# Feed-forward nets: one 512-column product of the high weights with both halves of the rows, summed by VectorE

**Trace summary.** The page is one execution under the profiler, slowest core; times in us unless marked ns, Lnnn a source line. Parts: engine busy times, 40 slices in busy tenths (PEclk is TensorE's granted clock), DMA queues, the critical chain, the costliest instruction groups (busy, mean ns, idle before and its releaser), DMA issues.

```text
span 2398.9 us, 34233 instructions
## 1 busy us (share of the span) xinstructions
PE 1921.8 (80%) x12667; PEld 1366.8 (57%) x12667; DVE 969.2 (40%) x1348; ACT 696.0 (29%) x963; POOL 40.6 (2%) x68
## 2 busy tenths in 40 slices
PE   6996655655555555565899999899989999989998
PEld 4774111211111111111799877799879988778997
DVE  3474000000000000000676576666656666666665
ACT  4331000000000000000444455444444444544443
POOL 0000000000000000000000000000000000000000
PEclk9997778778787778778999999999999999999999
DMA  9767999999999999999556553355535565344561
GB/s 370 251 241 331 429 428 429 428 428 429 428 428 428 428 428 428 428 428 410 181 199 217 163 157 123 122 176 196 189 107 182 186 203 176 124 136 150 171 208 55
DMA packets 174825, 660.85 MB, mean 275 GB/s; under 512 B 10053, under 2 KB 108142, under 8 KB 143734
## 3 DMA queue, kind: packets, MB, share of 16 engines
q1 hardware_dynamic: 171980, 654.12, 70.4%
q10 hardware_dynamic: 2376, 3.03, 0.6%
q0 software_dynamic: 352, 2.11, 0.2%
HBM read 656.60 MB, written 2.64 MB: 275 GB/s over the span
## 4 chain that ended last, share of the span: by engine, by line
issue 77%; PE 17%; DVE 3%; ACT 1%; POOL 1%; DMA 1%; POOLq 0%; ACTq 0%; DVEq 0%; PEldq 0%; PEld 0%
PE PS L1862 12%; PE PS L1577 2%; DVE units L205 1%; DVE arena L205 1%; DMA ring<-in_w_ada 1%; PE PS L1546 1%; ACT units L205 0%; POOL arena L604 0%; PE PS L1643 0%; PE PS L1661 0%; DVE hn L205 0%; POOLq L603 0%; POOLq L629 0%; DVE x L205 0%; DVE hT_split L205 0%
## 5 line engine op out<-in xcount | busy, mean ns | idle before, releaser
L205 DVE TENSOR_TENSOR units<-ring,units 128x1024 fp32r<-128x1024 f32 (+2 forms) x416 | 505.7, 1216 | 206.7 <-ACT units L205 172.1
L205 ACT ACTIVATE units<-ring 128x1024 fp32r<-128x1024 f32 (+2 forms) x416 | 438.0, 1053 | 482.7 <-PE PS L1862 447.4
L1862 PE MATMUL PS<-hT_split,units 128*128 128x256 f32 x4416 | 554.9, 286 | 10.0 <-DVE hT_split L205 8.4
L1862 PEld LDWEIGHTS PS<-hT_split,units 128*128 128x128 f32 x4416 | 547.8, 194 | 20.5 <-DVE hT_split L205 11.3
L205 DVE SCALAR_TENSOR_TENSOR arena<-arena,PS 128x512 f32<-128x512 f32 (+1 forms) x54 | 41.4, 767 | 802.5 <-ACT arena L205 513.1
L205 ACT ACTIVATE arena<-PS 32x256 f32<-32x256 f32 (+4 forms) x135 | 66.8, 495 | 945.9 <-PE PS L1832 310.7
L1862 PE MATMUL PS<-units,hT_split 128*128 128x512 f32 (+2 forms) x1248 | 294.2, 396 | 13.3 <-DVE hT_split L205 9.0
L1862 PEld LDWEIGHTS PS<-units,hT_split 128*128 128x128 f32 x1248 | 238.1, 195 | 61.3 <-DVE hT_split L205 9.8
L1862 PE MATMUL PS<-units,hid_split 128*128 128x512 f32 x1056 | 255.6, 392 | 0.0
L1862 PEld LDWEIGHTS PS<-units,hid_split 128*128 128x128 f32 x1056 | 192.8, 189 | 37.0 <-issue 0.9
L1824 PE MATMUL PS<-moe_ring,arena 128*32 128x512 f32 x768 | 124.5, 781 | 98.9 <-DMA moe_ring<-in_w_gate_e 55.8
(11 more groups left out here) (208 smaller groups left out, 1254.7 us busy)
## 6 DMA issues: line engine op xcount, KB each, us to landing
ring<-in_ffn_wi SPq DMA_DIRECT2D x88, 1024.0 KB, 5.4
ring<-in_w_gate_e SPq DMA_DIRECT2D x24, 2048.0 KB, 36.0
moe_ring<-in_w_up_e SPq DMA_DIRECT2D x24, 2048.0 KB, 36.4
ring<-in_w_down_e SPq DMA_DIRECT2D x24, 2048.0 KB, 35.6
moe_ring<-in_w_gate_e SPq DMA_DIRECT2D x24, 2048.0 KB, 36.7
ring<-in_w_up_e SPq DMA_DIRECT2D x24, 2048.0 KB, 36.5
moe_ring<-in_w_down_e SPq DMA_DIRECT2D x24, 2048.0 KB, 36.2
ring<-in_ffn_wo SPq DMA_DIRECT2D x44, 1024.0 KB, 4.9
```

The source lines that it names most:

```text
L205: return instruction(*args, **kwargs)
L1862: passes = [mm(out, lhs[i], rhs[j], start=start and i + j == 0, stop=stop and i == 1, **flags) for i, j in ((0, 0), (0, 1), (1, 0))]
```

**Old kernel.**

- time, median of 3 runs: 2400.02 us (2398.34 to 2401.73)
- the profiled execution's own time: 2400.93 us
- its span: 2398.9 us
- PE busy: 1921.8 us (80%)
- DVE busy: 969.2 us (40%)
- ACT busy: 696.0 us (29%)
- a net's stretch, 1250 to 1300 us: PE, DVE, ACT busy: 50.00, 31.24, 20.69 us

**Reference program.**

```python
def swiglu_ffn(x, wi, wo):                 # wi: (1024, 5632), wo: (2816, 1024)
    g, u = jnp.split(x @ wi, 2, axis=-1)
    return (jax.nn.silu(g) * u) @ wo

def second_block(x, p, ...):               # x: (1, 256, 1024) float32
    for i in range(2):
        x = x + 0.5 * swiglu_ffn(rmsnorm_2(x, ffn1_norm[i]), ffn1_wi[i], ffn1_wo[i])
        ...                                # mLSTM and window attention, mixed into x
        x = x + 0.5 * swiglu_ffn(rmsnorm_2(x, ffn2_norm[i]), ffn2_wi[i], ffn2_wo[i])
        gate = jax.nn.sigmoid(rmsnorm_2(x, ple_norm[i]) @ w_ple_gate[i])
        x = x + gate * (p[i] @ w_ple[i])
    return x

def reference(...):
    x = first_block(...)                   # retention, dilated attention, 16 experts
    return second_block(x, ...)
```

**Change tried.** In all slices but the last, the pass high weights x high rows and the pass high weights x low rows become one matmul with 512 moving columns: hT_split's two halves stand side by side, and the two results go to the two halves of one bank. The pass low weights x high rows is added to the bank's first half. Gate and up therefore have a bank each, and two slices alternate over banks 0 to 3. VectorE sums the two halves of each bank with a reduction, and then multiplies as before; its gate part no longer waits for the up product. TensorE waits before an up product until VectorE has taken the gate of the slice before.

```diff
--- before.py
+++ after.py
@@ -1248,20 +1248,34 @@
 
             def ffn_hidden(off, hidden, base):
 
-                def sub(c, hidden, base):
-                    act_, gu = f_act[:, c % 2, :], f_gu[:, c % 2, :]
-                    if c == FFN_SUBS - 1:
-                        down_rest(off, c, base)
-                    dve.wait_ge(S["unit_used"], base + (2 * off + gate_unit(c) + 2))
-                    tt(act_, PS[:, c % 4, 0:TOK], root_row, ALU.mult).then_inc(S["f_gate"], 1)
-                    tt(gu, act_, PS[:, c % 4, TOK:2 * TOK], ALU.mult)
-                    if c < FFN_SUBS - 1:
-                        down_rest(off, c, base)
+                def hidden_halves(c, act_, gu, hidden):
+
                     dve.wait_ge(S["f_tanh"], hidden + (c + 1))
                     stt(act_, f_tanh[:, c % 2, :], 1.0, gu, ALU.add, ALU.mult)
                     dve.run(V.tensor_copy, hid_split[:, 0, c % 2, :], act_)
                     tt(hid_split[:, 1, c % 2, :], act_, hid_split[:, 0, c % 2, :].bitcast(F32),
                        ALU.subtract).then_inc(S["f_hid"], 1)
+
+                def sub(c, hidden, base):
+                    act_, gu = f_act[:, c % 2, :], f_gu[:, c % 2, :]
+                    if c == FFN_SUBS - 1:
+                        down_rest(off, c, base)
+                    gate_bank, up_bank = 2 * (c % 2), 2 * (c % 2) + 1
+                    if c == FFN_SUBS - 1:
+                        dve.wait_ge(S["unit_used"], base + (2 * off + gate_unit(c) + 2))
+                        tt(act_, PS[:, gate_bank, 0:TOK], root_row, ALU.mult).then_inc(S["f_gate"], 1)
+                        tt(gu, act_, PS[:, gate_bank, TOK:2 * TOK], ALU.mult)
+                        hidden_halves(c, act_, gu, hidden)
+                        return
+                    dve.wait_ge(S["unit_used"], base + (2 * off + gate_unit(c) + 1))
+                    dve.run(V.reduce_sum, act_, PS[:, gate_bank, :].rearrange("p (i n) -> p n i", i=2), AX.X)
+                    tt(act_, act_, root_row, ALU.mult).then_inc(S["f_gate"], 1)
+                    if c < FFN_SUBS - 1:
+                        down_rest(off, c, base)
+                    dve.wait_ge(S["unit_used"], base + (2 * off + gate_unit(c) + 2))
+                    dve.run(V.reduce_sum, gu, PS[:, up_bank, :].rearrange("p (i n) -> p n i", i=2), AX.X)
+                    tt(gu, act_, gu, ALU.mult)
+                    hidden_halves(c, act_, gu, hidden)
                     if c + 2 < FFN_SUBS:
                         gate_up_rest(off, c + 2, base)
 
@@ -1922,17 +1936,28 @@
 
                 def ffn(off, hidden, base, turn, name):
 
-                    def up(c, base, turn=None):
+                    def up(c, hidden, base, turn=None):
                         for part in range(2):
                             n = 2 * off + gate_unit(c) + part
                             pe.wait_ge(S["unit_split"], base + (n + 1))
+                            if part == 1 and turn is None:
+                                pe.wait_ge(S["f_gate"], hidden + c)
                             for k in range(KT):
                                 if turn is not None and part == 0:
                                     pe.wait_ge(S["hT"], KT * turn + (k + 1))
-                                first, last = split_mm(PS[:, c % 4, part * TOK:(part + 1) * TOK],
-                                                       [unit(i, n, KT, P)[:, k, :] for i in range(2)],
-                                                       [hT_split[:, i, k, :] for i in range(2)],
-                                                       start=(k == 0), stop=(k == KT - 1))
+                                if c == FFN_SUBS - 1:
+                                    first, last = split_mm(PS[:, 2 * (c % 2), part * TOK:(part + 1) * TOK],
+                                                           [unit(i, n, KT, P)[:, k, :] for i in range(2)],
+                                                           [hT_split[:, i, k, :] for i in range(2)],
+                                                           start=(k == 0), stop=(k == KT - 1))
+                                    if k == 0:
+                                        first.then_inc(S["slot_used"], 1)
+                                    continue
+                                bank = 2 * (c % 2) + part
+                                first = mm(PS[:, bank, :].rearrange("p (i n) -> p i n", i=2), unit(0, n, KT, P)[:, k, :],
+                                           hT_split[:, :, k, :], start=(k == 0), stop=False, skip_group_check=True)
+                                last = mm(PS[:, bank, 0:TOK], unit(1, n, KT, P)[:, k, :], hT_split[:, 0, k, :],
+                                          start=False, stop=(k == KT - 1), skip_group_check=True)
                                 if k == 0 and c % 2 == 1:
                                     first.then_inc(S["slot_used"], 1)
                             last.then_inc(S["unit_used"], 1)
@@ -1954,18 +1979,18 @@
                                 last.then_inc(S["rows_done"], 1)
                         last.then_inc(S["unit_used"], 1)
 
-                    up(0, base, turn)
+                    up(0, hidden, base, turn)
                     row_of_roots(name, l)
                     for b in range(4):
                         mm(PS[:, 4 + b, 0:2], zeros[0:1, 0:P], zeros[0:1, 0:2], start=True, stop=False,
                            skip_group_check=True)
                     with pe.Fori(0, FFN_PAIRS) as b:
                         for c in range(4):
-                            up(c + 1, base + b * 12)
+                            up(c + 1, hidden + b * 4, base + b * 12)
                             down(c, hidden + b * 4, base + b * 12)
                     for c in range(4 * FFN_PAIRS, FFN_SUBS):
                         if c + 1 < FFN_SUBS:
-                            up(c + 1, base)
+                            up(c + 1, hidden, base)
                         down(c, hidden, base)
 
                 transpose_rows("ffn1", x, "x_layer", l, alone=(0, 4, 1, 5))
```

**Forecast.** TensorE bounds the nets before, VectorE mostly after: 7 x 0.51 + 14 x 0.15 = 5.7 us per net, 23 us for four, less about 1 us at net starts, gives 22 us less: 2378 us, range 2360 to 2397 us.

**Effect.** The edit hardly moved the run time (-0.37%).

The changed kernel takes 2389.8 us (median of 7 runs, 2386.41 to 2394.01) against 2398.97 us of the kernel before in the same comparison (7 runs, 2394.68 to 2401.73): ratio 0.9963, 95% interval 0.9951 to 0.9976. That is 9.2 us or 0.4% faster; forecast were 22 us, 2378 us with 2360 to 2397 us as the range. The time lies in the range, but the gain is under half of the forecast one.

The account below looks back on a forecast made before the run.

Parts of the forecast that it names:

- TensorE sets the pace before: Four feed-forward nets before the change: TensorE waits for nothing within a slice of 8.50 us, at granted clock 1.00.
- 215 ns for a 512-column product: TensorE's slice before: 12 products of 512 columns fill the 2.58 us beside 5.92 us of narrow products.
- 43 us for TensorE: 84 of 88 slices: 0.51 us less TensorE time each, 43 us in all if TensorE stayed the limit.
- VectorE becomes the limit at 8.3 to 8.4 us a slice: Changed slices: VectorE's work grows from 5.66 to 7.04 us, with gaps about 8.3 us, above TensorE's 7.99 us.
- Its sum costs 0.69 us as forecast: VectorE, two new sums a slice: 0.69 us each over 512 elements, by the reductions of that size.
- the gaps between VectorE's operations before: VectorE's slice before the change: about 0.9 us of gaps beside 5.66 us of work.
- 7.99 us: TensorE's slice after the change, down from 8.50 us; about six to eight slices of each net run at it.
- the forecast 20 us: Four nets: VectorE's limit leaves 23 us of TensorE's possible 43 us gain.
- a net's start waits about 1 us in all for the first gate: Start of the nets: a new wait for the first gate takes about 1 us off the 23 us gain.
- The forecast danger: VectorE's sums cost 1.1 us instead of 0.69; slice 9.1 us, time about 2445 us; chance of slower 0.11.
- the forecast 32 ns per step: TensorE, 16 times a slice: three narrow products (370 ns) become one wide and one narrow (338 ns).

**Why the kernel became faster, and by less than half of what was forecast.**

**Main cause.** In the nets TensorE is busy without a break, before and after, and its time is that of its products. Merging high weights x high rows with high weights x low rows turns three products of 256 columns into one of 512 and one of 256. The columns streamed stay 768; only what a product costs beyond its columns is saved once. That took TensorE from 360 to 352.5 ns per step of 128 rows of weights, 5.76 to 5.64 us for gate and up, 8.50 to 8.39 us for a slice, and the kernel went from 2398.97 to 2389.8 us. With the merged product alone taken apart again, banks, order and VectorE's sums kept, the slice was back at 8.50 us and the kernel at 2399.22 us against 2399.87 us before.

That 84 slices x 0.11 us make 9 us, as much as the medians differ, is in part luck. In the traces 20 slices of each net give 7.6 us, and the slice just ahead of these another 0.1 us a net; a new wait for VectorE at each net's last slice takes 2.2 us back. This leaves nearly 6 us, the lower end of the interval of the measured gain (5.8 to 11.8 us); the rest lies outside the nets (below).

**That TensorE sets the pace before: right.** Its products follow each other without a gap, at a granted clock of 1.00 (the full 2.4 GHz).

**The step that failed: 215 ns for a 512-column product.** The prediction took the 5.92 us that the profile gives as the duration of a slice's 48 narrow products for the time they hold the engine, 123.3 ns each, and gave the remaining 8.50 - 5.92 = 2.58 us to the 12 wide ones. But a group's duration ends with its last product's end, and the next group starts ahead of that: one 256-column product is shown as 0.28 us long, while the next product starts 0.11 to 0.12 us after it. By starts, the same 48 products take 5.76 us, 120 ns each, and the 12 wide ones 2.74 us, 229 ns each. With these the forecast would have been 229 + 120 = 349 ns per pair and 11 ns saved instead of 32: 0.18 instead of 0.51 us a slice, 15 us instead of 43 us for TensorE. Measured were 352.5 ns per pair, 7.5 ns saved. With the low-weight product widened to 512 columns as well, so that all products are wide, the kernel took 2518.04 us and its trace showed 227 ns for each of them; nothing measured is near 215.

The Trainium skill bears on this (Trainium Kernel Development and Optimization, Performance Expectations): it calls matmul busy time a bad metric for how close a kernel is to its roofline (the least time its work allows), because matmuls are pipelined. This trace agrees, with records of 0.28 us whose next start is 0.11 to 0.12 us away.

**Where the other 5 us of TensorE's gain went: into changing widths.** Between 349 and 352.5 ns a pair lie 5 us for all slices. A wide product among its like takes 227 ns and a narrow one 120 ns, 347 ns, but in turn they take 352.5 ns. With all eight wide products of a unit first and then the eight narrow ones, and without VectorE's sums, the pair took 347.5 ns and the slice 8.31 us. It is the wide product that pays: in turn it holds the engine for 236 ns and the narrow one for 117 ns. After a run of narrow products, too, the first five wide ones take 227 to 237 ns each and only the later ones a steady 227 ns, while the first narrow one after wide ones takes 113 to 114 ns; that is how the 12 wide products before the change came to 229 ns in the mean. How the moving operand lies isn't the reason: with both halves side by side the slice stayed at 8.39 us. Nor is VectorE's reading of the banks: without the sums it stayed at 8.39 us. Why a wide product takes longer after a narrow one is open.

The Trainium skill gives the isolated gap between matmuls at the full clock as N / 2.4 + 2.5 ns (TensorE: Matmul & The Clock Gate, Back-to-back issue gap); as an estimate from that page the pair would be 216 + 109 = 325 ns. The same section sets a stream of weight loads and matmuls apart from that, with about 131 ns for a matmul of 512 columns. This case measured 227 and 120 ns in streams where every product has its own weight load, 11 and 11 ns more than the isolated gap and far from 131 ns, and the measurement decides.

**That VectorE becomes the limit at 8.3 to 8.4 us a slice: right in size, and of less weight than forecast.** Its sum costs 0.69 us as forecast, its slice 8.17 us inside the loop and 8.39 us with the turn of the loop. (One term was misread: the gaps between VectorE's operations before add up to 0.73 us a slice and not to 0.9 us; the 8.3 us don't rest on it.) But TensorE did not fall to 7.99 us, it stopped at 8.39 us, level with VectorE. So VectorE took away not the forecast 20 us but about 3 us: 0.9 us in the slices (672.4 us with the sums, 671.5 us without) and 2.2 us in the wait at the last slice of each net. It does bar the way further: with TensorE's products grouped by width, the nets' slices took 671.9 us with the sums and 665.3 us without.

**That a net's start waits about 1 us in all for the first gate: not seen.** The only new wait in the nets is at the last slice of each, for the hidden rows: 0.4 us as shown, 0.5 to 0.6 us by the starts of the down products. The forecast danger, a sum of 1.1 us because it steps 256 columns through the bank (a size that no row had shown), did not come: 0.69 us.

**What comes on top: the stretches outside the nets.** The profiled execution gained 14.3 us, of which nearly 6 us are the nets' as counted above. In the four stretches between and after the nets, 5.0 us shorter in spite of the 2.2 us of the new wait, the mean granted clock is 0.97, 0.94, 0.96 and 0.96 instead of 0.96, 0.92, 0.95 and 0.92. Across kernels these stretches are shorter where the clock is higher: without the sums they take 539.6 us (0.97 in the second, 0.99 in the last), after the change 543.9 us, before 548.9 us, and 550.1 us in the kernel with grouped products and no sums (0.95, 0.92, 0.95, 0.96). So a few us of the difference between two profiled executions go with the clock. That slices of other lengths move the later stretches against the clock's changes fits these traces, but is not shown: each kernel has one trace, and the clock isn't all. The kernel with grouped products and the sums took from 2392.81 to 2405.16 us, with a granted clock of 0.900 in the first and 0.898 in the last, and its median of 2399.26 us against 2399.43 us before stays unexplained, as its traced execution was 6 us faster than that median.

**What to carry to other kernels.**

Cost pipelined matmuls by the distance of their starts, never by the duration of a group or by what is left beside it: here the first gave 229 ns and the second 215 ns for the same product, and 21 of the forecast 32 ns per step came from that. Merging products that share their weights saves no columns, only the 13 or so ns that each product cost here beyond them, and part of that goes again where wide and narrow products alternate. And when two engines end level, as here at 8.39 us a slice, making one faster is worth little until the other is, too: from 672.4 us for the nets' slices, grouping alone came to 671.9 us, leaving out the sums alone to 671.5 us, and both together to 665.3 us.

**What was not expected of the hardware.**

- At a granted clock of 1.00, products with a weight load each start 120 ns apart with 256 columns and 227 ns apart with 512, which is 13 ns beyond the columns at 2.4 GHz in both cases (106.7 and 213.3 ns). In turn, a pair takes 352.5 ns and not 347 ns: 236 ns for the wide product and 117 ns for the narrow one.
- A 512-column moving operand made of two runs of 256 columns that lie 2048 columns apart is as fast as one unbroken run (8.39 us a slice both times).
- Where VectorE's loop of four slices turns, one slice takes about 8.8 us and the next 8.43 us instead of 8.17 us, 0.9 us a turn. In a stream that has no slack this counts like work.
- The four stretches between and after the nets took from 539.6 to 550.5 us in the profiled executions of these kernels, of which the waits at the last slices explain 2 to 3 us; the second stretch took 60.1 us at a mean granted clock of 0.97 and 63.4 us at 0.92.
